# First head of the differential attention, end of each FFN, border to the GQA attention, and the maximum of its score rows: four places rewritten

## The chip, the cores and the metric

The kernel runs on one core of a Trainium2 chip. The metric is device microseconds of one execution. Before the change it took 3475.7 us, the median of three runs (3475.15 to 3479.78).

## The reference, cut to what matters

One inference step of a small trunk with two layers over 1152 tokens (1024 latent tokens that carry rotary positions, then 128 prompt tokens), model width 1024. Each layer is a token mixer and a ConvFFN; both are added to the residual stream behind an RMS norm with adaLN modulation. Layer 0 mixes by differential attention (8 heads, two softmax maps of head width 64 each), layer 1 by grouped-query attention (GQA: 16 query heads, 4 key heads of width 64, queries and keys RMS-normalised). The latent tokens attend to themselves and to 128 cached keys, the prompt tokens to themselves.

```python
def modulate(x, norm_w, shift, scale):
    return rms_norm(x, norm_w) * (1.0 + scale) + shift
def conv_ffn(h, w_up, conv_w, conv_b, w_down):
    u = h @ w_up                                        # 2 x 2816 columns
    up = jnp.pad(u, ((0, 0), (1, 1), (0, 0)))
    u = up[:, :s] * conv_w[0] + up[:, 1:s + 1] * conv_w[1] + up[:, 2:s + 2] * conv_w[2] + conv_b
    g, val = jnp.split(u, 2, axis=-1)
    return (jax.nn.silu(g) * val) @ w_down
p1 = softmax(q1 @ k1.T * scale); p2 = softmax(q2 @ k2.T * scale)   # layer 0
o = rms_norm((p1 - lam * p2) @ v, subln_w) * (1.0 - lam_init)
p = softmax(q @ k.T * scale); o = p @ v                            # layer 1
rope(x) = x * cos + rotate_half_axial(x) * sin
```

## The kernel before, in words

Every fp32 product is made of three matmuls of a rounded fp32 type (high by high, low by high, high by low; `product`, L192 to L194). The weights are loaded raw (`wr`) by SP, ScalarE (ACT) makes the high part `wh` with a copy and POOL the low part `wl` by a subtraction. The tokens lie along the free dimension in three blocks (NN) of 384 columns, which is what a matmul writes. A "unit" is 128 columns of a weight matrix; a unit on one block is a PSUM bank's worth, 24 matmuls (`linear_bank`). `normed_banks` does the same for a block whose normalisation is under way, eighth by eighth: it waits for each piece `k` of the normalised input.

**The stages in time.** The input phase (modulation, first norm) runs to 80 us, the differential attention to some 830, its output projection and the first FFN to 1784, the border from the FFN to the GQA attention to 1852, the attention to some 2490, the second output projection and FFN to 3446, the final norm to 3471.5. Between phases all engines meet at a barrier and the semaphores are cleared. Each engine has its own instruction list in a fixed order, written out by hand; what is to fill a gap (projections for the next head, transposes, the sums with the values) stands at a given place of these lists.

**The norm.** A class with one method per step: square on ACT (L368), sum of two eighths on POOL (`add`, L379), mean over partitions by a matmul with ones (L387), root on POOL (L399), spread back by a matmul (L405), the high part on ACT (L414), scale and low part on VectorE (DVE, L426 and L438).

**Input phase and first head.** `AHEAD_BANKS` (L450) says which banks of PSUM take the projections of the first key and query unit that PE makes in the input phase; before the change those are blocks 0 and 1, banks 0 to 3. SP loads the weights, then stores x (L530). In the differential attention (`phase_diff_attention`) a list FIRST gives PE's order in the first head: the key unit's third block (K2), the transposes of cached and new keys, the query unit's third block (Q2), then the value unit. ACT copies each bank out of PSUM. SP's queue is: load of the value weights, cached keys, the cosine table, `swap_keys` (8 DMAs that exchange halves of the rotary dimensions, into the buffer `rot`, L1260), load of the next key weights, store of the new keys, `swap_queries` (waits for the third rope step of the keys, because it writes the same buffer `rot`). DVE then does five rope steps for the keys and five for the queries (L1271 to L1279). With both rotated PE computes the first scores (L1826).

**The end of an FFN.** The up-projection runs unit by unit in groups of four (j = 0 to 3); the last unit's three banks are copied out one by one by ACT (`end_out`, L826). DVE makes the width-3 convolution in three pieces (`end_conv`, first step L1151, then the product with the gate L1160); piece n reaches one column into bank n + 1, so it waits for `end_out` n + 2. ACT rounds the product (`end_hi`, L832), POOL takes the low part (`al`, L933), after POOL's split of the down-projection weights (`dl`, L944). Then PE runs the last down-projection, whose results DVE adds to x (L311), and squares, sums and means of the next norm follow eighth by eighth. `next_hi` (L879) and `next_lo` (L950) are the two weight splits for the first two GQA units; on ACT and POOL they stand ahead of the squares and sums.

**The GQA attention.** Ahead of the border PE makes blocks 0 and 1 of the first key and query unit. Behind it come K2, the transposes of the cached keys, and then the list FIRST of the phase. The attention runs in steps of one query tile with two maps m (two heads that share keys). For a tile of 128 queries the scores of 1152 keys are made in three blocks n; for each block three passes x and the two maps one after the other (L2454). DVE takes the maximum of a map over the three banks (`maxima`, L2587) and multiplies it by the query's norm factor (L2591), ACT takes the exponential with the sum (L2291), PE transposes the probabilities (L2467), DVE and ACT copy them out, PE multiplies by the values. In some steps PE has value sums or projections of later heads between the scores and the transposes, in the others nothing.

```python
def maxima(j, t):
    for m in range(2):
        c = 2 * (TILES * j + t) + m + 1
        dve.wait_ge(b.s_mm, c)
        dve.reduce_max(b.nm[:, 0, m:m + 1], banks(g, m, t), AX.XY if t < QT else AX.X, negate=True).then_inc(b.mx, 1)
```

## Time and profile before

| | |
|---|---|
| median of the runs | 3475.7 us |
| profiled execution, its own time | 3473.29 us |
| its span in the profile | 3471.5 us |
| mean granted clock of TensorE, share of full speed | 0.982 |
| PE busy (matmuls) | 3284.7 us, 95% |
| PE weight loads, beside the matmuls | 3037.5 us, 87% |
| DVE busy | 1878.1 us, 54% |
| ACT busy | 1186.1 us, 34% |
| POOL busy | 952.6 us, 27% |
| DMA | 229.79 MB, mean 66 GB/s |

The span is the time from the first to the last recorded event; 1.8 us of the execution lie around it. PE is the matmul engine, PEld its loading of weights. Busy shares are averages over the whole span: what an edit is worth is decided by the wait that ends last at its place. Bracketed text in a row of the timeline is the idle time ahead of the instruction and what released it; "xN" counts instructions taken together.

### The profile page before, as it was taken

The page shows a single profiled execution, that of the slowest core. Times are in us where ns is not written, and L with a number is a line of the kernel's source. Part 1 is how long each engine was busy: PE and PEld are TensorE (multiplying, and loading weights), DVE is VectorE, ACT ScalarE, POOL GpSimd, SP SyncE. Part 2 cuts the span into 40 slices and gives each one's busy share as a digit, 9 for nine tenths or more (in the row PEclk, how much of TensorE's full clock was granted, in tenths as well). Part 3 has the DMA queues.
Part 4 walks back from the last instruction along what each step waited for, and adds up shares of the span by engine and source line. Part 5 has one row for each costly group of instructions (what it writes and reads, how often), then busy time and mean ns, then how long its engine had stood idle before and what let it go on. Part 6 is the DMA issues. An engine that isn't in the chain of part 4 may idle for free. (4 is left out here: it accounts for less than half of the span.)

```text
span 3471.5 us, 51842 instructions
## 1 busy us (share of the span) xinstructions
PE 3284.7 (95%) x20797; PEld 3037.5 (87%) x20797; DVE 1878.1 (54%) x2696; ACT 1186.1 (34%) x2113; POOL 952.6 (27%) x730
## 2 busy tenths in 40 slices
PE   6899999997999999999989999998899999999997
PEld 4788888886999999999988877776799999999997
DVE  5555666664275455555555566665336555555456
ACT  3344444444241212222133566655423212122122
POOL 1122222222342222323243122222143222323221
PEclk8999999999999999999999999999899999999999
DMA  6333333423211111111113111101331111111101
GB/s 242 89 108 108 106 113 111 120 80 117 91 62 43 37 42 36 42 42 49 42 43 83 31 32 36 30 24 36 114 95 60 43 36 36 42 54 42 36 31 61
DMA packets 206660, 229.79 MB, mean 66 GB/s; under 512 B 30564, under 2 KB 173533, under 8 KB 205341
## 3 DMA queue, kind: packets, MB, share of 16 engines
q1 hardware_dynamic: 186973, 162.69, 15.6%
q10 hardware_dynamic: 11664, 42.47, 3.8%
q0 software_dynamic: 7856, 22.29, 1.8%
q8 instruction: 118, 1.93, 0.2%
q14 instruction: 49, 0.40, 0.0%
HBM read 181.79 MB, written 31.98 MB: 62 GB/s over the span
## 5 line engine op out<-in xcount | busy, mean ns | idle before, releaser
L192 PE MATMUL psum<-Hh,wh 128*128 128x384 f32 x3264 | 1110.2, 340 | 30.6 <-PEq L498 11.3
L194 PE MATMUL psum<-Hl,wh 128*128 128x384 f32 x3264 | 1097.4, 336 | 0.0
L193 PE MATMUL psum<-Hh,wl 128*128 128x384 f32 x3264 | 1097.1, 336 | 0.0
L311 DVE SCALAR_TENSOR_TENSOR x<-psum,mod,x 128x384 f32<-128x384 f32 (+2 forms) x768 | 376.9, 514 | 633.0 <-PE psum L194 594.0
L192 PEld LDWEIGHTS psum<-Hh,wh 128*128 128x128 f32 x3264 | 617.5, 189 | 41.9 <-issue 32.3
L193 PEld LDWEIGHTS psum<-Hh,wl 128*128 128x128 f32 x3264 | 617.1, 189 | 0.0
L194 PEld LDWEIGHTS psum<-Hl,wh 128*128 128x128 f32 x3264 | 616.7, 189 | 0.0
L907 POOL TENSOR_TENSOR wl<-wr,wh 128x1024 fp32r<-128x1024 f32 x88 | 219.8, 2498 | 970.9 <-ACT wh L803 970.9
L856 ACT ACTIVATE ff_u<-psum 128x768 f32<-128x768 f32 x86 | 70.0, 813 | 1082.0 <-PE psum L194 1082.0
L1074 DVE SCALAR_TENSOR_TENSOR ff_c<-ff_u,par,ff_c 128x1153 f32<-128x1153 f32 x172 | 371.7, 2161 | 15.6 <-DVE ff_c L1071 5.2
L192 PE MATMUL psum<-ff_ah,ff_dh 128*128 128x384 f32 x1056 | 364.3, 345 | 13.2 <-DVE x L311 8.1
L194 PE MATMUL psum<-ff_al,ff_dh 128*128 128x384 f32 x1056 | 356.4, 337 | 0.0
L193 PE MATMUL psum<-ff_ah,ff_dl 128*128 128x384 f32 x1056 | 356.1, 337 | 0.0
L2587 DVE TENSOR_REDUCE ga_nm<-psum 128x1 f32<-128x1152 f32 x144 | 177.9, 1236 | 104.6 <-PE psum L2454 104.4
L192 PEld LDWEIGHTS psum<-ff_ah,ff_dh 128*128 128x128 f32 x1056 | 198.8, 188 | 32.0 <-DVE x L311 16.8
L1071 DVE TENSOR_SCALAR ff_c<-ff_u,par 128x1153 f32<-128x1153 f32 x86 | 80.1, 932 | 263.1 <-ACT ff_u L858 263.1
L1883 DVE TENSOR_REDUCE da_nb<-psum 128x1 f32<-128x1152 f32 x144 | 174.6, 1233 | 62.5 <-PE psum L1826 62.5
L2467 PE MATMUL psum<-ident,ga_e 128*128 128x128 f32 x1168 | 170.6, 287 | 32.6 <-ACT ga_e L2291 31.0
L193 PEld LDWEIGHTS psum<-ff_ah,ff_dl 128*128 128x128 f32 x1056 | 199.6, 189 | 0.0
L194 PEld LDWEIGHTS psum<-ff_al,ff_dh 128*128 128x128 f32 x1056 | 199.3, 189 | 0.0
L2467 PEld LDWEIGHTS psum<-ident,ga_e 128*128 128x128 f32 x1168 | 130.8, 145 | 77.4 <-ACT ga_e L2291 51.1
L2291 ACT ACTIVATE ga_e<-psum,ga_nm,ga_r 128x1152 f32<-128x1152 f32 x144 | 174.9, 1216 | 48.2 <-DVE ga_nm L2591 44.8
(237 smaller groups left out, 4396.0 us busy)
## 6 DMA issues: line engine op xcount, KB each, us to landing
wr<-w_up SPq DMA_DIRECT2D x88, 512.0 KB, 3.9
ff_dr<-w_down SPq DMA_DIRECT2D x22, 1024.0 KB, 6.0
da_mw<-mod_w ACTq DMA_DIRECT2D x40, 512.0 KB, 3.9
wr<-mod_w ACTq DMA_DIRECT2D x40, 512.0 KB, 4.8
wr<-w_qkv_diff SPq DMA_DIRECT2D x24, 512.0 KB, 19.1
x<-x_save SPq DMA_DIRECT2D x16, 576.0 KB, 6.3
in_mw<-mod_w SPq DMA_DIRECT2D x8, 1024.0 KB, 11.5
Hh<-oh_save SPq DMA_DIRECT2D x14, 576.0 KB, 9.6
```

The lines of the kernel that those rows point to most:

```text
L192: pe.matmul(out, w_hi, m_hi, start=start, stop=False)
L193: pe.matmul(out, w_lo, m_hi, start=False, stop=False)
L194: return pe.matmul(out, w_hi, m_lo, start=False, stop=stop)
L311: last = dve.scalar_tensor_tensor(g.x[:, m, lo:hi], g.PS[:, bank, lo - n * NB:hi - n * NB], g.mod[:, gate + m, cond:cond + 1], g.x[:, m, l ...
L856: act.activation(u[:, 1:1 + 2 * NB].rearrange("p (n t) -> p n t", n=2), PS[:, s:s + 2, 0:NB], ACT.Copy)
L907: pool.tensor_tensor(g.wl[:, j % 2, :, :], g.wr[:, j % 2, :, :], g.wh[:, j % 2, :, :].bitcast(F32), ALU.subtract).then_inc(b.w_lo, 1)
L1071: dve.tensor_scalar(c, u[:, 0:PADT], tap(0), bias, ALU.mult, ALU.add).then_inc(b.conv, 1)
L1074: dve.scalar_tensor_tensor(c, u[:, step:step + PADT], tap(step), c, ALU.mult, ALU.add).then_inc(b.conv, 1)
L1883: dve.reduce_max(b.nb[:, m:m + 1], banks(g, m, t), AX.XY if t < QT else AX.X, negate=True).then_inc(b.nmax, 1)
L2291: act.activation(like_banks(b.e[:, m, :], t), banks(g, m, t), ACT.Exp, bias=b.nm[:, 1, m:m + 1], scale=b.r[:, j % 2, t, m:m + 1], accum_ou ...
L2467: last = pe.transpose(out[:, c, :], b.e[:, m, (c0 + c) * P:(c0 + c + 1) * P], g.ident[:, :])
L2587: dve.reduce_max(b.nm[:, 0, m:m + 1], banks(g, m, t), AX.XY if t < QT else AX.X, negate=True).then_inc(b.mx, 1)
```

## The change

Four places are rewritten; what is computed stays the same.

1. **Input border and first head.** `AHEAD_BANKS` gets a third entry, banks 4 and 7, so all three blocks of the first key and query unit are made in the input phase. SP loads the first value weights there too, once POOL has split the first unit. FIRST drops K2 and Q2. SP issues the queries' swap right behind the keys' swap; in the first head it goes into the idle buffer `e1` instead of `rot`, so that it no longer waits for a rope step. ACT copies the six banks out first, then takes its modulation slice (`load_slice`).
2. **End of each FFN.** The last up unit is cut into 386, 384 and 382 columns, so that convolution piece n needs `end_out` n + 1 alone.
3. **Border to GQA.** The first four squares (ACT) and the sums that follow from them (POOL, `nx.add` for e below 4) stand ahead of the last rounding and the last low part; `next_hi` stands behind squares 8 and 12. K2 of the GQA attention is made ahead of the border, in bank 0, and the weight copy of the second key unit waits for nothing but its load.
4. **Maximum in two parts.** For the 8 latent tiles t below QT the first map's maximum is taken over banks 0 and 1 as soon as the second block is done (semaphore `s_two`), then over bank 2; one `scalar_tensor_tensor` joins the two (minimum of the negated values) and multiplies by the norm factor.

```diff
-AHEAD_BANKS = ((0, 2), (1, 3))
+AHEAD_BANKS = ((0, 2), (1, 3), (4, 7))
 ...
+            sp.wait_ge(b.w_lo, 1)
+            sp.dma_start(g.wr[:, 0, :, :], wq[:, :, 2 * HEADS * P:(2 * HEADS + 1) * P]).then_inc(w_in[0], 16)
             sp.wait_ge(b.x_e, 2 * TT)
 ...
-            for n in range(2):
+            for n in range(NN):
                 done = normed_banks(g, pe, nf, n, list(enumerate(AHEAD_BANKS[n])))
 ...
+    EARLY = 4 if nx else 0
+    END_UP = [(0, NB + 2), (NB + 2, 2 * NB + 2), (2 * NB + 2, T)]
 ...
                 end_hi(1)
+                for e in range(EARLY):
+                    next_square(e)
                 end_hi(2)
 ...
-                for j in range(2):
-                    next_hi(j)
-                for e in range(24):
-                    act.wait_ge(b.dn_add, DN * (GROUPS - 1) + e + 1)
-                    nx.square(act, e)
+                for e in range(EARLY, 24):
+                    next_square(e)
+                    if e in (8, 12):
+                        next_hi(e // 4 - 2)
 ...
                         for n in range(NN):
+                            if n == 2:
+                                for e in range(EARLY):
+                                    nx.add(pool, e)
                             pool.wait_ge(b.end_hi, n + 1)
 ...
                     if last and j == 3:
-                        bank.then_inc(b.end_mm, 1)
+                        end_bank(n).then_inc(b.end_mm, 1)
 ...
-            normed_banks(g, pe, nx, 1, [(0, 4), (1, 7)])[-1].then_inc(b.up_mm, 1)
+            normed_banks(g, pe, nx, 1, [(0, 4), (1, 7)])
+            normed_banks(g, pe, nx, 2, [(0, 0)])[0].then_inc(b.up_mm, 1)
 ...
-                    dve.wait_ge(b.end_out, min(n + 2, NN))
+                    dve.wait_ge(b.end_out, n + 1)
 ...
-    FIRST = [("W", 0, "k", 2), ("ck", 0), ("ko", 0), ("W", 0, "q", 2), ("W", 0, "v", 0), ("W", 0, "v", 1), ("W", 0, "v", 2)]
+    FIRST = [("ck", 0), ("ko", 0), ("W", 0, "v", 0), ("W", 0, "v", 1), ("W", 0, "v", 2)]
 ...
             def swap_queries(h):
-                sp.wait_ge(b.rope, 2 * ROPE_STEPS * h + 3)
+                if h:
+                    sp.wait_ge(b.rope, 2 * ROPE_STEPS * h + 3)
                 projected(h, "q")
-                rope_swap(sp, b.rot[:, :], b.q[:, 0:NS], b.qswap)
-
-            load_w(0, "v")
+                rope_swap(sp, query_rot(h), b.q[:, 0:NS], b.qswap)
+
             cached_keys(0)
             sp.dma_start(b.cos[:, :], a.rope_cos).then_inc(b.tab, 16)
             swap_keys(0)
+            swap_queries(0)
             load_w(1, "k")
             new_keys(0)
-            swap_queries(0)
 ...
-            load_slice(act, 0, 0)
             for (x, n), bank in AHEAD.items():
                 projected(("W", 0, x, n), PS[:, bank, :], b.ahead)
+                if (x, n) == ("k", 2):
+                    w_hi(0, "v")
+            load_slice(act, 0, 0)
 ...
-    AHEAD = [u for n in range(2) for u in (("K", 0, n), ("Q", 0, n))]
+    AHEAD = [u for n in range(2) for u in (("K", 0, n), ("Q", 0, n))] + [("K", 0, 2)]
 ...
                             if n == spans[-1][0] and x == 2:
                                 done.then_inc(b.s_mm, 1)
+                            elif (n, m, x) == (1, 0, 2):
+                                done.then_inc(b.s_two, 1)
 ...
-            project(("K", 0), 2)
             pe.wait_ge(b.ahead, 3)
 ...
             def maxima(j, t):
+                if t < QT:
+                    dve.wait_ge(b.s_two, QT * j + t + 1)
+                    dve.reduce_max(b.nm[:, 2, 0:1], g.PS[:, 0:2, 0:NB], AX.XY, negate=True).then_inc(b.mx, 1)
                 for m in range(2):
+                    scale = b.r[:, j % 2, t, m:m + 1]
+                    dve.wait_ge(b.s_mm, 2 * (TILES * j + t) + m + 1)
+                    if t < QT and m == 0:
+                        dve.reduce_max(b.nm[:, 0, 0:1], g.PS[:, 2, 0:NB], AX.X, negate=True).then_inc(b.mx, 1)
 ...
+                    if t < QT and m == 0:
+                        dve.scalar_tensor_tensor(b.nm[:, 1, 0:1], b.nm[:, 0, 0:1], b.nm[:, 2, 0:1], scale, ALU.min, ALU.mult)\
+                            .then_inc(b.nmax, 1)
```

## Rows read from the trace of the kernel before

**Rows 1.** Busy time by stretch, first FFN; us, each engine's busy us, PEclk, DMA share, GB/s.
```profile
1050.00:1100.00 50.00, 50.00 (x288) 49.54 (x287) 23.20 (x35) 9.84 (x16) 14.42 (x5) 1.00 0.08 22
```
**Rows 2.** PE's waits, whole execution: us in total, times, longest.
```profile
PE psum L2467 <- ACT ga_e L2291: 31.0, 46, 2.7
PE psum L192 <- POOL ff_al L933: 4.8, 2, 2.4
```
**Rows 3.** PE's timeline, first head: start, us, instruction, idle ahead of it.
```profile
80.47 0.66 PE L192 MATMUL psum<-Hh,wh 128*128 128x384 f32 x1 [11.31 <-PEq L498]
...
115.24 0.69 PE L1826 MATMUL psum<-da_nkh,da_nqh 64*128 64x384 f32 x2 [10.14 <-issue]
```
**Rows 4.** Timeline of POOL and PE, border from the first FFN to GQA.
```profile
1794.59 11.32 POOL L379 TENSOR_TENSOR ff_c<-ff_c 128x384 f32<-128x384 f32 x10 [1.66 <-ACT ff_c L368]
...
1802.62 1.41 PE L387 MATMUL psum<-ones_d,ff_c 128*128 128x1 f32 x6 [5.34 <-POOL ff_c L379]
```
**Rows 5.** Busy time by stretch, columns as in rows 1 (PE, PEld, DVE, ACT, POOL).
```profile
34.00:42.00 8.00, 5.51 (x32) 2.38 (x32) 2.67 (x4) 2.30 (x4) 4.10 (x3) 0.79 0.95 395
116.00:120.00 4.00, 4.00 (x21) 3.56 (x20) 1.44 (x2) 0.04 (x1) 0.00 (x0) 0.50 0.00 0
1784.20:1788.20 4.00, 3.88 (x21) 3.56 (x22) 3.71 (x7) 0.52 (x1) 0.86 (x1) 1.00 0.02 4
1804.00:1808.00 4.00, 4.00 (x14) 4.00 (x14) 0.69 (x2) 0.75 (x2) 2.31 (x3) 0.50 0.00 0
1812.00:1823.00 11.00, 9.56 (x52) 8.16 (x51) 10.09 (x24) 6.91 (x13) 9.54 (x8) 1.00 0.41 146
```
**Rows 6.** Timeline of POOL, DVE and PE, end of the first FFN.
```profile
1774.53 5.74 POOL L944 TENSOR_TENSOR ff_dl<-ff_dr,ff_dh 128x2048 fp32r<-128x2048 f32 x1
...
1778.11 2.37 DVE L1151 TENSOR_SCALAR ff_c<-ff_u,par 128x384 f32<-128x384 f32 x1 [2.33 <-ACT ff_u L826]
...
1783.42 0.68 DVE L1151 TENSOR_SCALAR ff_c<-ff_u,par 128x384 f32<-128x384 f32 x1 [1.03 <-ACT ff_u L826]
...
1784.14 0.41 PE L192 MATMUL psum<-ff_ah,ff_dh 128*128 128x384 f32 x1 [2.42 <-POOL ff_al L933]
```
**Rows 7.** Timeline of PE, start of the GQA attention.
```profile
1851.77 0.66 PE L192 MATMUL psum<-Hh,wh 128*128 128x384 f32 x1 [4.24 <-PEq L743]
...
1859.78 0.41 PE L2494 MATMUL psum<-ident,ga_pt 128*128 128x128 f32 x2 [0.85 <-DMA ga_pt<-cache_k_gqa]
```
**Rows 8.** Timeline of DVE, end of the input phase and first head.
```profile
78.75 0.75 DVE L438 SCALAR_TENSOR_TENSOR Hl<-in_full,mod,Hh 128x256 fp32r<-128x256 f32 x2 [0.28 <-ACT Hh L414]
...
96.43 1.22 DVE L1271 TENSOR_TENSOR da_k<-da_k,da_cos 128x1024 f32<-128x1024 f32 x1 [5.90 <-DMA da_rot<-da_k]
...
98.95 3.43 DVE L1275 TENSOR_TENSOR da_k<-da_k,da_rot 128x1024 f32<-128x1024 f32 x1
...
109.20 1.23 DVE L1271 TENSOR_TENSOR da_q<-da_q,da_cos 128x1024 f32<-128x1024 f32 x1 [4.43 <-DMA da_rot<-da_q]
```
**Rows 9.** Timeline of SP's issues and of POOL, first head.
```profile
88.16 5.05 SPq L1260 DMA_DIRECT2D da_rot<-da_k  x8
...
98.91 2.39 POOL L1685 TENSOR_TENSOR wl<-wr,wh 128x1024 fp32r<-128x1024 f32 x1 [7.42 <-ACT wh L1569]
...
102.41 4.95 SPq L1260 DMA_DIRECT2D da_rot<-da_q  x8
```
**Rows 10.** Timeline of DVE, ACT and PE, one step of the GQA attention.
```profile
2018.74 1.36 DVE L2587 TENSOR_REDUCE ga_nm<-psum 128x1 f32<-128x1152 f32 x1 [1.65 <-PE psum L2454]
...
2020.39 1.31 ACT L2291 ACTIVATE ga_e<-psum,ga_nm,ga_r 128x1152 f32<-128x1152 f32 x1 [0.65 <-DVE ga_nm L2591]
...
2021.85 1.20 PE L2467 MATMUL psum<-ident,ga_e 128*128 128x128 f32 x9 [0.55 <-ACT ga_e L2291]
```
**Rows 11.** DVE's groups by form, 1930 to 2380: busy us, mean ns, idle ahead.
```profile
L2587 DVE TENSOR_REDUCE ga_nm<-psum 128x1 f32<-128x128 f32 x12 | 3.5, 288 | 1.0 <-PE psum L2454 1.0
```
**Rows 12.** PE's waits, 1930 to 2380: us in total, times, longest.
```profile
PE psum L2467 <- ACT ga_e L2291: 16.5, 40, 0.6
```

More of the change, by code:

```diff
@@ L702, in phase_trunk, with end_pieces @@
     END_COLS = [(0, NB), (NB, 2 * NB), (2 * NB, PADT)]
-    def end_pieces(n):
-        return [(n * NB, (n + 1) * NB, 0)] if n < NN - 1 else [(n * NB, NS, 0), (NS, T, 1)]
+    EARLY = 4 if nx else 0
+    END_UP = [(0, NB + 2), (NB + 2, 2 * NB + 2), (2 * NB + 2, T)]
+    def end_pieces(n, blocks=None):
+        lo, hi = (blocks or [(n * NB, (n + 1) * NB) for n in range(NN)])[n]
+        return [(lo, hi, 0)] if n < NN - 1 else [(lo, NS, 0), (NS, T, 1)]
     def groups(eng, body):
@@ L824, in end_out @@
                 act.wait_ge(b.end_mm, n + 1)
-                for lo, hi, pad in end_pieces(n):
-                    done = act.activation(b.u[:, 1, 1 + lo + pad:1 + hi + pad], PS[:, 3 + n, lo - n * NB:hi - n * NB], ACT.Copy)
+                for lo, hi, pad in end_pieces(n, END_UP):
+                    done = act.activation(b.u[:, 1, 1 + lo + pad:1 + hi + pad],
+                                          PS[:, 3 + n, lo - END_UP[n][0]:hi - END_UP[n][0]], ACT.Copy)
                 done.then_inc(b.end_out, 1)
@@ L951, in next_lo @@
                                        ALU.subtract).then_inc(b.w_lo, 1)
-                for e in range(24):
+                for e in range(EARLY, 24):
                     nx.add(pool, e)
@@ L974, in _, with end_bank @@
                     nf.spread(pe, e // 4 - 4)
+            def end_bank(n):
+                lo, hi = END_UP[n]
+                for k in range(KC):
+                    last = product(pe, PS[:, 3 + n, 0:hi - lo], g.wh[:, 1, k, :], g.wl[:, 1, k, :], g.Hh[:, k, lo:hi], g.Hl[:, k, lo:hi],
+                                   k == 0, k == KC - 1)
+                return last
             def up(i, j, first, last):
@@ L1508, in projected @@
                 if h == 0:
-                    sp.wait_ge(b.ahead, len(AHEAD))
-                for n in range(NN) if h else (2,):
+                    sp.wait_ge(b.ahead, NN if x == "k" else 2 * NN)
+                    return
+                for n in range(NN):
                     ring.wait_read(sp, free, ("W", h, x, n))
@@ L1567, in w_hi @@
             def w_hi(h, x):
-                act.wait_ge(b.w_in, 16 * (unit(h, x) - 1))
+                if unit(h, x) > 2:
+                    act.wait_ge(b.w_in, 16 * (unit(h, x) - 2))
                 act.activation(g.wh[:, slot(h, x), :, :], g.wr[:, 0, :, :], ACT.Copy).then_inc(b.w_hi, 1)
@@ L1662, in _ @@
                     keys_out(use)
-                if use == ("W", 0, "k", 2):
-                    w_hi(0, "v")
-                if use == ("W", 0, "q", 2):
+                if use == ("W", 0, "v", 0):
                     w_hi(1, "k")
@@ L1765, in key_rows @@
                 else:
-                    ring.wait_read(pe, free, ("W", h, "k", 2))
+                    if h:
+                        ring.wait_read(pe, free, ("W", h, "k", 2))
                     src = b.k[:, NKEY:KW]
@@ L1829, in scores @@
                                 done.then_inc(b.s_mm, 1)
+            pe.wait_ge(b.ahead, NN)
             for use in FIRST:
+                if use == ("W", 0, "v", 0):
+                    pe.wait_ge(b.ahead, len(AHEAD))
                 do(use, 0)
-            pe.wait_ge(b.ahead, len(AHEAD))
             for r in range(ROUNDS):
@@ L2217, in w_hi @@
                 act.wait_ge(w_in[i % 2], loaded(x))
-                act.wait_ge(b.full, ring.done(last_bank(UNITS[i - 2])))
+                if i > 2:
+                    act.wait_ge(b.full, ring.done(last_bank(UNITS[i - 2])))
                 act.activation(g.wh[:, i % 2, :, :], g.wr[:, i % 2, :, :], ACT.Copy).then_inc(b.w_hi, 1)
```

37 lines of the change are left out of this document (23 added, 14 removed).

## The prediction

> **What bounds the kernel now.** I read the busy time by stage first. Inside an FFN group TensorE (PE) is busy without a break, 288 matmuls in 50.0 us, 0.174 us each [rows 1]; nothing there can be hidden better, and the change touches no such group. So only the time counts in which PE waits. The list of PE's waits names the candidates: the transposes of the GQA probabilities wait 46 times for ScalarE's exponential, 31.0 us in all, and the start of the last down-projection waits twice, 4.8 us, for POOL's low part `al` [rows 2]. The PE timeline adds three single holes: 11.31 us at the border from the input phase to the first attention head and 10.14 us ahead of the first scores [rows 3], and 5.34 us in the border between the FFN and GQA [rows 4]. The reader is to see in each whether the last releaser is moved by an edit.
>
> The clock matters as much as the holes. Behind the 10.14 us hole PE's granted clock is 0.50, the 1.2 GHz level, for the whole stretch 116 to 120; so it is behind the 5.34 us hole (1804 to 1808); behind a hole of 2.42 us it is 1.00 (1784.2 to 1788.2) [rows 3 to 6]. After 4.24 us of idling matmuls last 0.66 us against 0.41 [rows 6, 7]. I price a fall at 2.5 us: some 5 us at half rate, an estimate from these stretches of at least 4 us.
>
> **Part 1, input border and first head.** K2 and Q2 (the third token block of the first key and query units) move from behind the border into the input phase: 48 matmuls, 8.3 us. There the normalisation on VectorE (DVE) sets the pace: it ends at 79.50 [rows 8], PE idles meanwhile, and six matmuls per piece (1.04 us) fit between its pieces. PE worked 9.56 of 11.0 us in a similar stretch, 1812 to 1823, at clock 1.00 [rows 5], so I take full rate. PE then ends one piece after DVE: +1.1 us on the border. The load of the first value weights moves ahead as well, on SP's queue, past POOL's first weight split and before the store of x. It falls into a stretch in which the DMA engines are busy 0.95 of the time [rows 5]: bounds 0 and 1.3 us (0.5 MB at 395 GB/s), I take 0.5, since most of it runs behind the last token tile. The border thus opens at about 82.2 instead of 80.5.
>
> By the Trainium skill, "DMA: Bandwidth & Descriptors", section "Issuing engines are not separate DMA queues", transfers from SP and POOL interleave on the same 16 engines. By that the whole 1.3 us would be paid, and the sum would be 0.8 us smaller.
>
> Behind the border the key copies no longer wait for a bank: three ScalarE copies, then SP issues the keys' swap at about 83.5, not 88.16, and the queries' swap right behind it (5.05 us of issuing per swap [rows 9]), into a buffer of its own. From issue to DVE's use it took 8.3 and 6.8 us [rows 8, 9]; I take 7.5, so DVE starts at 91.0 (before: 96.43). Five rope steps take 6.0 us (109.20 to 115.24); keys end at 97.0, queries follow with no wait: 103.0. One step took 3.43 us where its neighbour took 1.22, at the same moment as POOL's weight split [rows 8, 9]; that split moves later too (SP's weight load now stands behind both swaps) and will hit a query step instead: +2.2. First scores at 105.2 instead of 115.24: -10.0 us. The value banks (12.5 us at full rate, 15 with a slow start, from about 87.2) end near 102, so PE's hole shrinks from 10.14 to some 3.2 us. Does the clock fall? 3.2 lies between 2.42 (kept) and 4.24 (fell), a little nearer to the first: I take kept, another -2.5. Part 1: **-12.5 us**, bounds -7 (swaps at 8.3, the load at 1.3, the clock falls) and -15 (no collision).
>
> The Trainium skill, "TensorE: Matmul & The Clock Gate", section "What's actually happening", says that "the default state is throttled, and activity releases the throttle", and that the point of the change varies with when work arrives. By it the hole may lower the clock as well as not; the sum would be 2.5 us smaller if it did. No row here has a hole of this length.
>
> **Part 2, end of each FFN.** The last up unit's first bank gets two more columns, so that the first convolution piece needs that bank alone and not the second. That removes a wait of DVE for ScalarE's copy. But the piece that waited, a TENSOR_SCALAR issued at 1778.11, lasted 2.37 us where the next one of its size lasted 0.68; POOL's split of the down weights ran from 1774.53 to 1780.27, and the piece ended as that did [rows 6]. Issued 2.3 us earlier, at 1775.8, it meets the same operation, which has then been waiting since 1774.53. So its end, and PE's start at 1784.14, stay: **0 us**. Bounds: 0 and -2.42 per FFN. Only the second piece comes 1 us earlier, where PE needs nothing.
>
> **Part 3, border to GQA.** POOL's sums of squares began at 1794.59, behind the last low part and two weight roundings on ScalarE, and ran 1.13 us each; PE stood 5.34 us for the seventh of them [rows 4]. Now four squares, three sums, precede the last piece and the roundings go behind squares 8 and 12. Three sums, 3.4 us, and the 2.0 us of roundings leave the path: the wait goes, and with it the slow clock: -5.3 - 2.5. Against it: the early sums take POOL's and DVE's common operand path while DVE convolves [rows 6], and the next four sums pile up ahead of the second block's root: +0.4 by my walk through the order. K2 of GQA moves ahead of this border and trails DVE's last normalisation: +0.8. Behind the border it covered a wait: PE used 7.1 us on it and then still waited 0.85 us for the cached keys, which landed at 1859.78, 8.0 us behind the start [rows 7]. That landing does not move, so the bank saved becomes idle time and Q2 behind it runs at half rate: +2.5, a loss. Part 3: **-4.1 us**, bounds 0 and -8.
>
> **Part 4, maximum in two parts.** On 64 tiles the first maximum is split into 768 and 384 columns; the first part starts when the second of three score blocks is done, three matmul pairs or 0.52 us earlier. DVE is free then: it idled 1.65 us for PE [rows 10]. The price is one more instruction. A 128-column reduction takes 0.288 us, one of 1152 takes 1.36 [rows 10, 11]: 1.05 ns a column and 0.155 fixed. Back to back, I charge 0.12 with the longer last step: the exponential comes 0.40 us earlier, and the second map's as well, since both DVE and ScalarE carry the shift on. That is below the 0.65 us for which ScalarE waits. Of PE's waits, 40 make up 16.5 us, in 20 pairs; the first of a pair is 0.55 [rows 10, 12], so the second is near 0.27. 0.40 comes off each pair. The longer ones at the end (14.5 us in 6) hold five such steps. 25 x 0.40 = **-10.0 us**; bounds -5 and -13. The 39 other tiles have other work on PE in front: nothing.
>
> **Sum.** -12.5 + 0 - 4.1 - 10.0 = -26.6 us against the profiled execution, 3473.3 us (span 3471.5): 3446.7. The median of the runs is 2.4 above it: **3449 us**.
>
> **Rivals.**
> (a) The DVE piece of part 2 takes the common path ahead of POOL, or the end is set otherwise than I read it: -2.42 in each FFN, 3444 us. For it: both waits are put down to `al` [rows 2]. Against: the 2.37 us [rows 6], and POOL still owes its low part. 10%.
> (b) The split maximum gains nothing, because its extra instructions and the second map's maximum eat the 0.52 us: 3459 us. For it: DVE does more work in every tile; against: the idle 1.65. 11%.
> (c) The two swaps, the tables and the modulation slices crowd each other and part 1 yields 4 us: 3457.5. For it: 8.3 us for the swap that ran beside loads. 8%.
> (d) The border does not yield: POOL and DVE hold each other up and the mean still waits: +7.4, 3456.5. 5%.
> (e) Several of (b) to (d), that is, the edits do not do what they say: within 7 us of 3475.7. 5%.
> (f) Slower: DVE reading the first two score banks slows PE's writes of the third. At double the spacing of those three pairs, 0.52 us on 64 tiles, +33.4, and part 4's 10.0 is gone: 3492 us. It turns the result beyond 0.37 us per tile. Against: these rows [rows 10, 12] are from steps in which DVE copies from PSUM beside PE. 3%.
>
> **How the numbers follow.** The forecast has 58%; its own range, from the bounds of parts 1, 3 and 4, is 3441 to 3458. To leave out no more than 2 in 10 the range takes in (a) to (d): 3437 to 3463. About 0.2%, 7 us, can be told from no change: faster 58 + 10 + 11 + 8 + 5 = 92%, same 5%, slower 3%.
>
> **What would show it.** Part 1: first scores near 105, hole ahead of them near 3 us, clock behind it 1.00. Part 2: the first DVE piece issued at about 2 us earlier and ending together with POOL's split all the same, the 2.42 us wait still there twice. Part 3: no 5 us wait at the mean; some 8 us of idling ahead of the cached keys' transposes. Part 4: pairs near 0.15 and 0.27 us. It is wrong if the pairs stay at 0.55, or if PE waits for `al` no more.

## The result, and the profile after

| | before | changed |
|---|---|---|
| median of five runs on the same chip | 3478.85 us | 3459.29 us (3458.66 to 3462.19) |
| ratio to before, 95% interval | | 0.9948 [0.9935, 0.9962] |
| a later set of five runs | 3475.41 us | 3454.06 us, 0.9941 [0.9928, 0.9955] |
| span of the profiled execution | 3471.5 us | 3457.5 us, in the second set 3450.1 us |
| DVE busy, instructions | 1878.1 us, 2696 | 1892.2 us, 2760 |

The kernel is 0.5 to 0.6% faster, 18 to 21 us by the two ratios. The forecast was 3449 us, 26.6 less than before, with a range of 3437 to 3463. Two profiles of the same changed program differ by 7.4 us in their span; why, the last section shows.

A hole is a stretch in which PE stands idle. The list of PE's waits of the changed kernel (us in total, times, longest) answers to [rows 2] and [rows 3]:

```profile
PE psum L2506 <- ACT ga_e L2328: 21.0, 46, 2.3
PE psum L2532 <- DMA ga_pt<-cache_k_gqa: 8.4, 1, 8.4
PE psum L1860 <- DVE da_nql L1305: 8.1, 1, 8.1
PE psum L192 <- POOL ff_al L949: 4.9, 2, 2.4
```

The GQA wait fell by 10.0 us at the same 46 places. The wait for the low part `al` is unchanged. Two long holes stand in the list now: the one ahead of the first scores shrank only from 10.14 to 8.1 us, and the one for GQA's cached keys grew from 0.85 to 8.4.

**First head**, timelines of SP and DVE, and PE's first scores, as [rows 3, 8, 9]:

```profile
83.56 5.04 SPq L1286 DMA_DIRECT2D da_rot<-da_k  x8
...
95.17 1.23 DVE L1297 TENSOR_TENSOR da_k<-da_k,da_cos 128x1024 f32<-128x1024 f32 x1 [2.17 <-DMA da_rot<-da_k]
...
99.81 3.55 DVE L1305 TENSOR_TENSOR da_nkl<-da_k,da_nkh 128x1280 fp32r<-128x1280 f32 x1
103.40 1.22 DVE L1297 TENSOR_TENSOR da_q<-da_q,da_cos 128x1024 f32<-128x1024 f32 x1
...
109.38 0.69 PE L1860 MATMUL psum<-da_nkh,da_nqh 64*128 64x384 f32 x2 [8.09 <-DVE da_nql L1305]
```

The swap is issued 4.6 us earlier than before, but DVE starts only 1.3 us earlier. One step takes 3.55 us; the queries follow without a wait. First scores: 5.9 us earlier.

**End of the first FFN**, POOL, DVE and PE, as [rows 6]:

```profile
1772.05 5.73 POOL L960 TENSOR_TENSOR ff_dl<-ff_dr,ff_dh 128x2048 fp32r<-128x2048 f32 x1
...
1773.23 4.77 DVE L1177 TENSOR_SCALAR ff_c<-ff_u,par 128x384 f32<-128x384 f32 x1
...
1780.54 1.14 POOL L949 TENSOR_TENSOR ff_al<-ff_c,ff_ah 128x384 fp32r<-128x384 f32 x1 [2.76 <-ACT ff_ah L840]
...
1781.93 0.41 PE L192 MATMUL psum<-ff_ah,ff_dh 128*128 128x384 f32 x1 [2.44 <-POOL ff_al L949]
```

The convolution piece no longer waits for the second copy, is issued at once, and takes 4.77 us: until POOL's split is done (1777.78).

**Border to GQA**, PE, as [rows 4, 7]: the 5.34 us for the mean are 0.34, and the hole for the cached keys is new.

```profile
1797.18 0.47 PE L387 MATMUL psum<-ones_d,ff_c 128*128 128x1 f32 x3 [0.34 <-POOL ff_c L379]
...
1853.44 0.45 PE L2532 MATMUL psum<-ident,ga_pt 128*128 128x128 f32 x1 [8.38 <-DMA ga_pt<-cache_k_gqa]
```

**One GQA step**, the step of [rows 10], DVE, ACT and PE. The second transposes of the pair, first before the change, then the changed kernel's step:

```profile
2023.31 0.88 PE L2467 MATMUL psum<-ident,ga_e 128*128 128x128 f32 x6 [0.26 <-ACT ga_e L2291]
```
```profile
2012.26 0.96 DVE L2628 TENSOR_REDUCE ga_nm<-psum 128x1 f32<-128x768 f32 x1 [1.03 <-PE psum L2491]
2013.14 0.55 DVE L2633 TENSOR_REDUCE ga_nm<-psum 128x1 f32<-128x384 f32 x1
2013.72 0.22 DVE L2640 SCALAR_TENSOR_TENSOR ga_nm<-ga_nm,ga_r 128x1 f32<-128x1 f32 x1
...
2014.04 1.31 ACT L2328 ACTIVATE ga_e<-psum,ga_nm,ga_r 128x1152 f32<-128x1152 f32 x1 [0.28 <-DVE ga_nm L2640]
...
2015.49 1.20 PE L2506 MATMUL psum<-ident,ga_e 128*128 128x128 f32 x9 [0.17 <-ACT ga_e L2328]
2016.95 0.33 PE L2506 MATMUL psum<-ident,ga_e 128*128 128x128 f32 x1 [0.26 <-ACT ga_e L2328]
```

DVE waits 1.03 us for the second block, where it waited 1.65 for the third. ACT's wait falls from 0.65 to 0.28, the first of PE's pair from 0.55 to 0.17; the second stays at 0.26.

### The profile page after: what moved, and what is told of

It is laid out like the page before. It is cut to its first block and busy times, and to the rows that moved or that the text cites. A ratio compares the mean times of both kernels' runs of the same rounds, so it can differ in the third digit from the quotient of the medians.

```text
span 3457.5 us, 51921 instructions
## 1 busy us (share of the span) xinstructions
PE 3290.0 (95%) x20797; PEld 3038.1 (88%) x20797; DVE 1892.2 (55%) x2760; ACT 1186.2 (34%) x2113; POOL 953.5 (28%) x730
## 5 line engine op out<-in xcount | busy, mean ns | idle before, releaser
L192 PE MATMUL psum<-Hh,wh 128*128 128x384 f32 (+1 forms) x3264 | 1110.2, 340 | 21.7 <-DVE Hl L438 7.3
L194 PE MATMUL psum<-Hl,wh 128*128 128x384 f32 (+1 forms) x3264 | 1096.4, 336 | 0.0
L193 PE MATMUL psum<-Hh,wl 128*128 128x384 f32 (+1 forms) x3264 | 1096.2, 336 | 0.0
L1652 ACT ACTIVATE da_e<-psum,da_nb 128x1152 f32<-128x1152 f32 x144 | 162.0, 1128 | 67.1 <-DVE da_nb L1919 66.8
## 6 DMA issues: line engine op xcount, KB each, us to landing
in_mw<-mod_w SPq DMA_DIRECT2D x8, 1024.0 KB, 11.4
```

The costliest lines, as they stand in the source:

```text
L192: pe.matmul(out, w_hi, m_hi, start=start, stop=False)
L193: pe.matmul(out, w_lo, m_hi, start=False, stop=False)
L194: return pe.matmul(out, w_hi, m_lo, start=False, stop=stop)
L1652: act.activation(like_banks(e, t), banks(g, m, t), ACT.Exp, bias=b.nb[:, m:m + 1], accum_out=b.l[:, m:m + 1]).then_inc(b.exp, 1)
```

## The experiments

Each run is an edit of the changed kernel. Medians are of five or more runs, ratios are to the kernel before on the same chip. The intervals are some 0.14% wide to either side, 5 us, so most single edits are told apart by the rows of their traces. This table is worked out from starts and ends of rows in each trace: (a) the first score of the first head; (b) from the end of the first low part `al` at the first FFN's end to the end of DVE's last piece of the next norm; (c) from there to the first GQA score; (d) from the first to the last GQA score.

| run | median us | ratio [95%] | a | b | c | d |
|---|---|---|---|---|---|---|
| before | | 1 | 115.24 | 67.56 | 61.14 | 573.60 |
| changed | 3459.29 | 0.9948 [0.9935, 0.9962] | 109.38 | 62.01 | 63.30 | 564.05 |
| changed, again | 3454.06 | 0.9941 [0.9928, 0.9955] | 109.55 | 62.11 | 62.29 | 560.63 |
| maximum whole | 3470.34 | 0.9982 [0.9973, 0.9991] | 110.37 | 61.20 | 63.45 | 575.46 |
| end banks of 384 | 3457.85 | 0.9945 [0.9932, 0.9959] | 108.91 | 61.26 | 63.70 | 565.01 |
| slice later | 3455.52 | 0.9935 [0.9921, 0.9948] | 105.69 | 61.20 | 63.55 | 564.99 |
| split in two | 3454.19 | 0.9938 [0.9924, 0.9953] | 110.02 | 62.43 | 63.42 | 560.76 |
| K2 behind | 3454.72 | 0.9941 [0.9927, 0.9954] | 109.34 | 62.16 | 61.57 | 564.03 |
| Q2 first | 3451.67 | 0.9936 [0.9923, 0.9950] | 109.30 | 61.33 | 60.85 | 564.21 |
| early off | 3463.06 | 0.9966 [0.9953, 0.9978] | 109.19 | 67.25 | 63.91 | 564.23 |
| combined | 3445.30 | 0.9915 [0.9901, 0.9928] | 107.15 | 62.38 | 62.56 | 561.74 |
| key split late | 3454.67 | 0.9942 [0.9928, 0.9956] | 106.85 | 60.92 | 63.86 | 564.93 |
| combined, second | 3446.67 | 0.9917 [0.9903, 0.9930] | 103.81 | 61.93 | 57.64 | 562.53 |
| clock held | 3458.96 | 0.9952 [0.9938, 0.9965] | 110.42 | 62.12 | 64.47 | 561.81 |

The stretches scatter without an edit of theirs. Eight profiles have the changed kernel's first head: their keys' swap is issued between 83.22 and 84.77 us and (a) lies between 108.91 and 110.37; from the swap's issue to the first scores they take 25.4 to 26.1 us. Stretch (c) is 62.29 to 64.47 us in the nine profiles that keep K2 and Q2 of the GQA attention in place.

**Maximum whole** (part 4 undone).

```diff
-                if t < QT:
-                    dve.wait_ge(b.s_two, QT * j + t + 1)
-                    dve.reduce_max(b.nm[:, 2, 0:1], g.PS[:, 0:2, 0:NB], AX.XY, negate=True).then_inc(b.mx, 1)
...
-                    if t < QT and m == 0:
-                        dve.scalar_tensor_tensor(b.nm[:, 1, 0:1], b.nm[:, 0, 0:1], b.nm[:, 2, 0:1], scale, ALU.min, ALU.mult)\
-                            .then_inc(b.nmax, 1)
-                    else:
+                    if True:
                         dve.tensor_tensor(b.nm[:, 1, m:m + 1], b.nm[:, 0, m:m + 1], scale, ALU.mult).then_inc(b.nmax, 1)
```

> The changed kernel with the first map's maximum of each GQA tile taken in one part again (part 4 undone). Theory: part 4 brought what was forecast, because the exponential starts earlier. Then the stretch from the first to the last GQA score, 564.05 us in the changed kernel, is back near the 573.6 us of the kernel before, PE's wait for the exponential is back near 31 us (21.0 in the changed kernel), and the whole kernel is 9.5 us slower than the changed one (8 to 11). Rival: the shorter stretch came from elsewhere in the change (a clock level, another order of arrival); then the stretch stays below 567 us and the whole is less than 3 us slower.

PE's list of waits has the old sum again:

```profile
PE psum L2504 <- ACT ga_e L2328: 31.1, 46, 2.7
```

Stretch (d) is 575.46 us, 11.4 more than in the first and 14.8 more than in the second profile of the changed kernel, and the ratio goes from 0.9948 or 0.9941 to 0.9982, 12 to 14 us, more than the 8 to 11 expected. Set side by side, the exponentials of this run fall behind those of the changed kernel by 0.40 us at each step without other work on PE. Part 4 brought it, and the rival is out.

**End banks of 384** (part 2 undone).

```diff
-    END_UP = [(0, NB + 2), (NB + 2, 2 * NB + 2), (2 * NB + 2, T)]
+    END_UP = [(n * NB, (n + 1) * NB) for n in range(NN)]
...
-                    dve.wait_ge(b.end_out, n + 1)
+                    dve.wait_ge(b.end_out, min(n + 2, NN))
```

> The changed kernel with the last up unit of each FFN in three banks of 384 columns again and the convolution waiting for the copy after it (part 2 undone, all else kept). Theory A: part 2 saves nothing at PE's start and costs something: POOL's low part took 1.14 us instead of 0.86, and behind the hole of 2.44 us the granted clock was 0.72 for the next 6 us, at 2.42 us in the kernel before it was 1.00. Undone, the low part takes 0.86 again, the clock stays at 1.00 behind both FFN ends, and the whole is 2 to 4 us faster than the changed kernel. Theory B: the fall of the clock there is chance; then the whole is within 1 us of the changed kernel. Rival C: the earlier convolution pays after all, somewhere behind PE's start; then the whole is 2 us or more slower.

The low part takes 0.87 us again, the hole is 2.42 and the clock behind both FFN ends 1.00 (busy time by stretch: us, PE, PEld, DVE, ACT, POOL, clock, DMA share, GB/s):

```profile
1780.25:1784.25 4.00, 3.87 (x21) 3.55 (x22) 3.71 (x7) 1.58 (x3) 1.26 (x2) 1.00 0.01 4
3400.91:3404.91 4.00, 3.87 (x21) 3.55 (x22) 3.71 (x7) 0.53 (x1) 0.86 (x1) 1.00 0.00 0
```

Rival C finds no support in the rows: (b) is 61.26 us, and 60.92 to 61.33 in the four profiles with parts 2 and 3 whose clock stood at 1.00 there too. The whole cannot tell 2 us. That part 2 lowers the clock (theory A) is not shown: the median lies 1.4 us lower, inside the interval. In the nine profiles that kept part 2 and POOL's whole split, the clock fell behind 10 of the 18 FFN ends; in this run and the kernel before behind none of 4. That is too few to settle it, and it stays open.

**Slice later.**

```diff
-            load_slice(act, 0, 0)
             for use in FIRST:
...
+            load_slice(act, 0, 0)
```

> The changed kernel with the load of the next modulation slice (two transfers of 512 KB, first read at 140.6 us) issued behind the first head's value banks instead of ahead of the cached-key copies. Theory 1: the two tables and the slice fill the DMA engines, so the keys' swap, issued at 83.56, lands late (7.0 us for each of its eight transfers, 2.3 in the kernel before). Without the slice each takes 4 us or less, DVE starts its first key step near 91.5 instead of 95.17, the first scores come near 105.7 instead of 109.38, and the whole is 3 to 4 us faster. Theory 2: the queries' swap right behind the keys' swap takes the bandwidth; then the first key step stays within 1 us of 95.2 and the whole within 1 us.

From issue to landing the eight transfers of the keys' swap took (median, last column) 2.3 us before, 7.0 in the changed kernel and 3.4 here. The three fences are the DMA views of the first head, 80 to 112 us, in that order:

```profile
da_rot<-da_k SPq DMA_DIRECT2D x8, 64.0 KB, 2.3
```
```profile
da_rot<-da_k SPq DMA_DIRECT2D x8, 64.0 KB, 7.0
```
```profile
da_rot<-da_k SPq DMA_DIRECT2D x8, 64.0 KB, 3.4
```

DVE starts on the keys at 91.48, the first scores come at 105.69. Theory 1 holds with its numbers, but for the first two transfers, which took 4.5 and 4.2 us; theory 2 is out, for the queries' swap was where it was. By the Trainium skill, "DMA: Bandwidth & Descriptors", section "Issuing engines are not separate DMA queues", transfers issued by different engines share the same DMA engines; the trace agrees, since a load issued by ScalarE delayed a swap issued by SP by 3.6 us.

**Split in two.**

```diff
                             done.then_inc(b.end_lo, 1)
+                            if n == 0:
+                                down_lo(D // 2, D)
...
-                        pool.tensor_tensor(b.dl[:, :, :], b.dr[:, :, :], b.dh[:, :, :].bitcast(F32),
-                                           ALU.subtract).then_inc(b.d_lo, 1)
+                        down_lo(0, D // 2 if last else D)
```

(`down_lo` is that subtraction on a range of columns; PE waits for the second half ahead of the fifth of eight column units.)

> The changed kernel with POOL's split of the last down-projection weights cut in two column halves, the second behind the low part of the first convolution piece. Theory: the first convolution piece on DVE (4.77 us, where the second takes 0.47) is held by POOL's split, as its twin in the kernel before was (2.37 us). With half the split it ends near 1775.2 instead of 1778.0, PE waits less than 0.5 us for the low part instead of 2.44 in both FFNs, the clock stays up, and the whole is 5 to 8 us faster. Rival 1: the piece is slow by itself (it waits for what ScalarE copies, or for its own reads); then it stays over 4 us and the whole within 1 us. Rival 2: the second half of the split holds DVE's next pieces and sums instead, and PE waits for those; then the 2.44 us goes and a like wait comes up behind it, and the whole gains less than 2 us.

End of the second FFN, POOL, DVE and PE:

```profile
3391.53 3.51 POOL L939 TENSOR_TENSOR ff_dl<-ff_dr,ff_dh 128x1024 fp32r<-128x1024 f32 x1
...
3392.71 2.55 DVE L1184 TENSOR_SCALAR ff_c<-ff_u,par 128x384 f32<-128x384 f32 x1
...
3398.91 2.71 POOL L939 TENSOR_TENSOR ff_dl<-ff_dr,ff_dh 128x1024 fp32r<-128x1024 f32 x1
...
3399.20 0.41 PE L192 MATMUL psum<-ff_ah,ff_dh 128*128 128x384 f32 x1 [0.23 <-POOL ff_al L953]
```

The piece ends with POOL's half, and PE's 2.44 us are 0.23: the wait that part 2 cuts at was POOL's split all along, and rival 1 is out. The gain is smaller than expected, though. From the first product of an FFN's down-projection to its last this profile is 2.4 us shorter than the first of the changed kernel at each FFN (776.63 for 779.08 and 769.91 for 772.33 us). But against the profiles with the whole split whose clock stayed up behind the hole (five at the first FFN, 777.57 to 777.76, and four at the second, 770.22 to 770.81) only 0.9 to 1.1 and 0.3 to 0.9 us are left. Rival 2 has a part of the rest: behind each FFN's end stands a new wait of 1.1 us for DVE's sums, and PE's waits for these sums in the whole kernel rose, in the changed kernel and here,

```profile
PE psum L192 <- DVE x L311: 10.7, 26, 1.0
```
```profile
PE psum L192 <- DVE x L311: 13.1, 29, 1.1
```

by 2.4 us in all. By the Trainium skill, "SBUF — State Buffer", section "Who interferes with whom", VectorE and GpSimd share a pair of ports that one instruction holds to its end, and a tensor_scalar can be among those that ask for it; the rows agree: a piece whose twin took 0.47 or 0.68 us lasted 2.37, 4.77 and 2.55, and ended 0.2 us behind POOL's operation each time (1780.48 for 1780.27, 1778.00 for 1777.78, 3395.26 for 3395.04).

**K2 behind**, and **Q2 first**, two ways at the hole for the cached keys. In the first the weight copy of the second key unit also waits again as it did before the change.

```diff
-            normed_banks(g, pe, nx, 2, [(0, 0)])[0].then_inc(b.up_mm, 1)
...
+            project(("K", 0), 2)
             pe.wait_ge(b.ahead, 3)
```

> The changed kernel with K2 of the GQA attention behind the border again, the early squares and sums kept. Theory: K2 ahead of the border costs: it trails DVE's last normalisation and leaves PE idle for the cached keys. From the end of DVE's last piece to the first GQA score the changed kernel takes 63.3 us, the kernel before took 61.1; undone it is back at 61 to 62 and the whole is about 2 us faster than the changed kernel (0 to 4, since the clock behind a hole can move it by 1.5 us). Rival: K2 ahead pays in the new surroundings; then the stretch is longer than 63.3 us and the whole 2 us or more slower.

Stretch (c) is 61.57 us as expected, against 63.30 and 62.29: K2 ahead cost 0.7 to 1.7 us by these two profiles, and up to 2.9 by the nine that keep it. The whole does not tell it: the ratio is that of the second set of the changed kernel.

```diff
-                    sp.dma_start(ck[:, p, m * DH:(m + 1) * DH], a.cache_k_gqa[0, 0, 2 * p + m]).then_inc(b.ck_in, 16)
...
+                    pool.dma_start(ck[:, p, m * DH:(m + 1) * DH], a.cache_k_gqa[0, 0, 2 * p + m]).then_inc(b.ck_in, 16)
...
+            project(("Q", 0), 2)
             pe.wait_ge(b.ahead, 3)
             pe.wait_ge(b.ck_in, 16 * 4)
...
-            project(("Q", 0), 2)
```

> The changed kernel with Q2 of the GQA attention ahead of the cached keys' transposes, and the four loads of the cached keys issued by POOL, not by SP behind two weight loads. Theory: the 8.38 us hole behind the border is the landing of the cached keys and nothing else; now Q2 covers it and the keys land before it ends. PE waits less than 1 us there, the stretch from the end of DVE's last piece to the first GQA score falls from 63.3 to 56 to 58 us, and the whole is 5 to 7 us faster than the changed kernel. Rival: behind it the next wait is due anyway (weights of the second key unit, the roots of the norm, the rotation of keys and queries); then the hole moves to another place of that stretch, which stays over 61 us, and the whole gains less than 2 us.

```profile
1850.74 0.66 PE L2533 MATMUL psum<-ident,ga_pt 128*128 128x128 f32 x2 [3.25 <-DMA ga_pt<-cache_k_gqa]
```

A miss by more than half: (c) is 60.85 us, a gain of 1.4 to 2.5 where 5.3 to 7.3 were expected. The keys were issued by POOL from 1843.51 on and still took 5.2 us each to land, the same as from SP, beside two weight loads and two tables. 3.25 us of the hole stay.

**Early off** (squares, sums and roundings in the old order).

```diff
-    EARLY = 4 if nx else 0
+    EARLY = 0
...
+                for j in range(2):
+                    next_hi(j)
...
-                    if e in (8, 12):
-                        next_hi(e // 4 - 2)
```

> The changed kernel with no early squares and sums and with both weight roundings ahead of the squares again, K2 still ahead of the border. Theory: the order of ACT and POOL is what removed PE's wait of 5.34 us for the seventh sum and the low clock behind it. Undone, a wait of 4.5 to 5.5 us at the mean is back, the granted clock behind it is 0.50, the stretch from the first low part (1781.7) to the end of DVE's last piece grows from 62.0 to 67 to 69 us, and the whole is 5 to 8 us slower than the changed kernel. Rival: the wait had gone by the other parts; then it is under 2 us and the whole less than 3 us slower.

```profile
1799.70 0.56 PE L387 MATMUL psum<-ones_d,ff_c 128*128 128x1 f32 x2 [5.33 <-POOL ff_c L379]
```

The wait is back to within 0.01 us, the clock of the 4 us behind it is 0.50, and (b) is 67.25 us, against 60.92 to 61.33 in the four runs of the changed order and the whole split whose clock also stood at 1.00 at the FFN's end (maximum whole, slice later, Q2 first, key split late): 5.9 to 6.3 us. The whole is 6 to 9 us slower than the changed kernel by the two ratios, where 5 to 8 were expected.

**Key split late**, for the long rope step.

```diff
-                if use == ("W", 0, "v", 0):
-                    w_hi(1, "k")
+            act.wait_ge(b.rope, 2 * ROPE_STEPS)
+            w_hi(1, "k")
```

> The changed kernel with the weight split for the next head's keys (ScalarE's copy, then POOL's subtraction) behind the first head's last rope step, not behind its first value bank. Theory: the DVE step that took 3.55 us (its twin for the queries takes 1.36) was held by POOL's subtraction on their common operand path. Then no rope step is over 1.6 us, the five key steps take 6.0 us, not 8.2, and the first scores come 2.1 us earlier, near 107.3. PE then waits up to 1.5 us for the late low part of the key weights behind the scores, so that the whole is 0.5 to 2 us faster. Rival: the long step has another cause (its write, or the landing of the queries' swap in the neighbouring buffer); then it stays over 3 us and the first scores within 0.5 us of 109.4.

```profile
99.33 1.49 DVE L1305 TENSOR_TENSOR da_nkl<-da_k,da_nkh 128x1280 fp32r<-128x1280 f32 x1
100.86 1.23 DVE L1297 TENSOR_TENSOR da_q<-da_q,da_cos 128x1024 f32<-128x1024 f32 x1
...
106.85 0.69 PE L1860 MATMUL psum<-da_nkh,da_nqh 64*128 64x384 f32 x2 [5.35 <-DVE da_nql L1305]
110.38 0.69 PE L192 MATMUL psum<-Hh,wh 128*128 128x384 f32 x1 [0.29 <-POOL wl L1718]
```

The step of 3.55 us takes 1.49, no step is over 1.5, and from the swap's issue to the first scores it takes 23.1 us, 2.3 to 3.0 less than in the eight profiles above. PE pays 0.29 us for the late weights. Which step is held differs between profiles of the same first head: the keys' last in both profiles of the changed kernel, the queries' first, at 3.25 to 3.28 us, in the six others. The rival is out. The whole did not show the gain: its median lies with the changed kernel's.

**Clock held.** 42 matmuls whose result nobody reads; the kernel's output is untouched.

```diff
                 do(use, 0)
+            for i in range(14):
+                k = i % KC
+                product(pe, PS[:, 0, 0:NB], g.wh[:, 0, k, :], ..., g.Hl[:, k, 0:NB], True, True)
```

> The changed kernel with 42 matmuls (14 products) that nobody reads put into PE's hole ahead of the first scores; they write a score bank that the scores overwrite. Theory: the low clock behind that hole comes from PE's idling, and its price is the 2.5 us that the prediction put on a fall. Then the hole shrinks from 8.1 to under 1.5 us, the granted clock of the 4 us from the first score on is 1.00 instead of 0.50, and from the first score to the second tile's first exponential it takes 9 to 9.6 us instead of 11.68 and 10.87 in the two profiles of the changed kernel, with the first scores still near 109.4. Rival 1: the work behind the first scores is set by DVE and ScalarE; then that stretch stays over 10.5 us although the clock is up. Rival 2: the clock falls behind the hole all the same, whatever PE does in it. The whole kernel is 0 to 3 us faster by the theory, within the scatter of single executions.

```profile
110.42:114.42 4.00, 4.00 (x31) 3.75 (x31) 2.03 (x2) 0.64 (x1) 0.00 (x0) 1.00 0.01 4
```

The hole is 1.20 us, the clock behind it 1.00. From the first score to the second tile's first exponential it takes 9.53 us, against 11.68 and 10.87: 1.3 to 2.2 us for one fall. Both rivals are out. The whole is not faster, where 0 to 3 us, within the scatter, were expected; the clock fell at both FFN ends of this profile (0.61, 0.62).

**Combined**: slice later, split in two and Q2 first. **Combined, second**: slice later, key split late, split in two, K2 behind, and Q2 between K2 and the cached keys.

> The changed kernel with three edits together: the modulation slice issued later, POOL's last split in two halves, and Q2 with the cached keys' loads as in the run with Q2 first. Theory: the three gains lie in different stages and add up: 3.7 us at the first scores, 4.9 us at the two FFN ends, 5 to 7 us at the start of the GQA attention, together 13 to 16 us on the changed kernel, near 3445 us. Rival: they share slack or are given back at the next hole's clock; then the whole is above 3450 us.

> The changed kernel with five edits: the modulation slice later, the key weights' split behind the last rope step, POOL's last down split in two halves, K2 of the GQA attention behind the border again, and Q2 between K2 and the cached keys' transposes (the cached keys on SP's queue as in the changed kernel). Theory: K2 and Q2 together cover the landing that Q2 alone did not (3.25 us were left of 8.38): PE waits less than 0.5 us there, and the stretch from DVE's last piece to the first GQA score falls to 58.5 to 60.5 us (63.3 in the changed kernel, 61.6 with K2 behind, 60.9 with Q2 first). With 3.7 us from the slice, 1 to 2 from the key weights and 4.9 at the FFN ends the whole is 14 to 17 us faster than the changed kernel and 1 to 5 us faster than the first combination. Rival: the next wait behind the cached keys holds the stretch above 61 us; then it is level with the first combination.

The first gives 3445.30 us, ratio 0.9915 [0.9901, 0.9928]: faster than the changed kernel by 9 to 11.5 us, by the two ratios of that one, where 13 to 16 were expected. The shares of Q2 and of the split were over-priced, as their own runs show. The rival, above 3450 us, did not come true. In the second PE no longer waits for the cached keys, (c) is 57.64 us, 5.7 less than in the changed kernel, and the first scores stand at 103.81. Yet its ratio is level with the first one's, 0.9917, where 1 to 5 us were expected; the two intervals, 4.6 us to either side, do not exclude them. Its first stage gives back: the second tile's first exponential comes 12.94 us behind the first score, 1.3 to 2.1 more than in the changed kernel, with a hole of 2.10 us ahead of the first score, the clock at 0.55 behind it, and a wait of 0.58 us for the late key weights. What the rest went to was not traced.

**Changed, again.** The same program, no edit.

> The changed kernel itself once more, for a second profile of the same program. Theory: behind a hole of about 2.4 us in PE's work the clock falls or not by chance, not by the program. Then the holes come back with the same lengths (2.48 us near 379, 2.44 us at both FFN ends, 1.76 us near 2615), but at least one of these four, behind which the granted clock was 0.67, 0.69, 0.58 and 0.60 in the first profile, has 1.00, and the stages between holes take the same time to 0.1 us. Rival: the program's timing sets it; then all four fall again and the first and second profile agree to 0.5 us at every stage.

The rows stand in the last section. The four named holes come back with their lengths (2.48, 2.44, 2.44 and 1.77 us), and (a) and (b) agree to 0.2 us; at two of the four named places the clock was 1.00 now. The rival is out, its 0.5 us per stage broken by 3.4 us in (d).

## Why the prediction was right, and where it was not

The measured 3459.29 us lies in the stated range, 3437 to 3463, but that range takes in rivals (a) to (d). It is 10 us above the forecast and just outside the forecast's own range, 3441 to 3458, and it is near what rival (c) gave, 3457.5. (How 3441 to 3458 follows from the bounds the prediction does not say; added up they give 3440 to 3464.) Three of the four parts came out by their mechanism; part 1 is where most of the gap lies.

**Part 4, forecast -10.0: right.** DVE's earlier start (1.65 to 1.03), the fixed price of one more instruction and the carry through ACT came out: 0.40 us a step, as named, and pairs of 0.17 and 0.26 where 0.15 and 0.27 were named. The GQA scores take 9.6 and 13.0 us less. Counted from the first GQA score, the exponentials of the two profiles of the changed kernel agree to 0.1 us until 2376 us and then part twice, by 1.5 and 1.8 us, both times where the clock is lower in the first: what is over 10 goes with the clock. Rivals (b) and (f) are out by it.

**Part 2, forecast 0: right, and for the reason given.** The piece was issued earlier and still ended with POOL's split, PE's wait stayed twice (4.9 us). The low part cost 0.28 us more, which the forecast didn't have. Rival (a), that the piece takes the common path first, did not happen; the run with the split in two shows what it would have been worth: 0.3 to 2.4 us an FFN.

**Part 3, forecast -4.1: right in its sum, both terms a little large.** (b) and (c) together are 3.4 and 4.3 us shorter in the two profiles than before. The early squares and sums gave 5.9 to 6.3 us where 7.4 were taken (5.3 and 2.5 for the clock, less 0.4). K2 ahead cost 0.7 to 2.9, where 0.8 and 2.5 were taken. The 8 us of idling for the cached keys came as named (8.38 and 8.28).

**Part 1, forecast -12.5: wrong by half.** The border opened at 82.22 (82.2 named), the swap was issued at 83.56 (83.5; between profiles of the same input phase this differs by 1.6 us, so it cannot tell the 0.5 us taken for the load from 1.3), the value banks ended at 101.3 (102), the collision cost 2.1 us (2.2). The step that failed is "From issue to DVE's use it took 8.3 and 6.8 us; I take 7.5": it took 11.6. Both old values came from swaps issued when the tables and the modulation slice had landed or nearly so; the change moves the swap up into them. This is rival (c), to which 8% was given: it left 4 us of part 1, and 5.9 came; 3.7 of the loss went when the slice was moved. From it the second miss follows: the hole is 8.1 us, not 3.2, the clock falls, and the 2.5 us for it are not had. The price itself was high: 1.3 to 2.2 us. The part's lower bound was too near as well: its three terms, 0.8, 0.8 and 2.5, leave 8.4 of the 12.5 us, not 7, and either is above what came. No run undoes part 1; its 5.9 us are read from (a).

With the measured sizes the sum is -5.9 (part 1), +0.3 an FFN, -3.4 to -4.3 (part 3) and -10: some -19 us, where the two ratios give -18 and -21. The two profiles, whose spans are 14.0 and 21.4 us shorter than that of before, lie on both sides of it.

## What to carry to other kernels

A transfer that is issued earlier is priced by what the DMA engines do at its new time, not by how long it took at the old one. Before a wait is cut, look at the length of the instruction behind it: here those that took 2.6 to 10 times their twin's time were held by another engine's operation, and the one that started earlier was held to the same end; it helped to cut the holder. Behind holes of 0.7 to 8 us a fall of the clock cost 1 to 2.2 us on top, so compare stages over several profiles, and trust a whole-kernel difference only beyond the scatter.

## What the runs showed of the hardware that had not been expected

The prediction ordered the clock by the length of the hole: kept behind 2.42 us, low behind 4.24. Two profiles of one program show that length does not decide it below that. Busy time by stretch in the first profile of the changed kernel, at holes of 2.48, 2.44, 0.68 and 2.44 us (the third stretch begins 1.2 us ahead of its hole's end, the others at it):

```profile
379.16:383.16 4.00, 4.00 (x13) 3.27 (x14) 0.54 (x1) 0.00 (x0) 0.00 (x0) 0.67 0.00 0
1781.93:1785.93 4.00, 4.00 (x17) 4.00 (x18) 2.35 (x5) 1.44 (x3) 0.86 (x1) 0.69 0.02 4
2376.00:2379.00 3.00, 2.32 (x18) 2.11 (x17) 1.60 (x5) 0.92 (x3) 2.62 (x4) 0.72 0.01 3
3404.10:3408.10 4.00, 4.00 (x14) 4.00 (x15) 1.66 (x4) 0.52 (x1) 0.86 (x1) 0.58 0.00 0
```

The same four places in the second profile:

```profile
378.47:382.47 4.00, 4.00 (x11) 3.23 (x12) 0.54 (x1) 0.00 (x0) 0.00 (x0) 0.57 0.00 0
1780.64:1784.64 4.00, 4.00 (x15) 4.00 (x16) 2.04 (x5) 1.10 (x3) 0.86 (x1) 0.64 0.02 4
2373.80:2376.80 3.00, 2.31 (x24) 1.86 (x23) 2.03 (x6) 0.86 (x3) 2.62 (x4) 1.00 0.01 3
3398.01:3402.01 4.00, 4.00 (x23) 3.94 (x24) 2.93 (x7) 0.53 (x1) 0.87 (x1) 1.00 0.00 0
```

The column to read is the third from the right, the granted clock: 0.72 against 1.00 around the hole of 0.68 us and 0.58 against 1.00 behind the last one, the same program on the same data. Behind the hole of 2.48 us the clock fell in 9 of the 14 profiles of this study. A fall cost 1.3 to 2.2 us in the first head and 1.5 and 1.8 us at the two GQA steps where the profiles part. At the FFN ends PE's last product comes 1.0 to 2.1 us later where the clock fell, of which 0.7 to 1.2 reach the end of the next norm in (b). The mean granted clock of the two profiles is 0.982 and 0.985, and the kernel before had 0.982 too. That makes the 7.4 us between the two spans likely, though not every us of it was traced. The rule of the Trainium skill that the prediction names ("TensorE: Matmul & The Clock Gate", section "What's actually happening"), that the point of the change varies with when work arrives, fits this better than an order by length; what sets it in one execution no row here shows.
